# A third PSUM bank in the expert loop, rounded slot weights, later LayerNorm rows, an earlier selection turn

### What is the reference?

```python
x = layer_norm(alpha * x + mix, ln1_g[l], ln1_b[l])
...
def step(acc, blk):
    tok, w, e = blk
    xb = hp[tok]
    y = (jax.nn.silu(xb @ w_gate[e]) * (xb @ w_up[e])) @ w_down[e]
    return acc.at[tok].add(y * w[:, None]), None
```

### What does the change do?

- The two-bank rotations of the gather and of the combine move: the gather alternates between `swing[1]` and `ps_proj[0]`, the combine between `swing[1]` and `ps_proj[1]`. `swing[0]` is left to the transposes of `hidden` and of `select` and to the slot weights. The first quad's own gather, before the loop, keeps the old banks. The waits around the transposes go with it.
- The slot weights are matmuls with the rounded `select` as stationary operand and with `quad_w` as a rounded part and its remainder, eight columns, in place of float32 matmuls of four columns. VectorE makes the remainder with one more subtract for each quad, and adds the two parts with a reduce where it copied before.
- The fetch of the LayerNorm 1 rows `ln_g` and `ln_b` (and of the router bias) waits for six more units of the output projection.
- In the first quad the transposes of `select` stand ahead of those of `hidden`.

```diff
         job_first = at("job_first", [P, MAX_JOBS], I32, 197.125)
-        quad_w = at("quad_w", [P, TT, 4], F32, 197.25)
-        slot_w = at("slot_w", [P, 2], F32, 197.28125)
+        quad_w = at("quad_w", [P, TT, 2, 4], F32R, 197.25)
+        slot_w = at("slot_w", [P, 2], F32, 197.3125)
...
-        def gather_swing(t):
-            return t % 2 if t < 4 else (t + 1) % 2
+        first_banks = [swing[(t if t < 4 else t + 1) % 2] for t in range(8)]
+        quad_banks = [swing[1], ps_proj[0][:, :]] * 4
+        rows_banks = [swing[1], ps_proj[1][:, :]] * 4
+        job_banks = swing * 4
...
@@ -596,6 +596,7 @@
             pool.wait_ge(s_mm, BASE_OUT)
             pool.dma_start(acc[:, :, :], x2.rearrange("(a p) c -> p a c", p=P)).then_inc(s_xr, 16)
             pool.wait_ge(s_mlo, 4)
+            pool.wait_ge(s_mm, BASE_OUT + 6)
             pool.dma_start(ln_g[:, :], ln1_g.to_broadcast([P, D])).then_inc(s_lnp, 16)
             pool.dma_start(ln_b[:, :], ln1_b.to_broadcast([P, D])).then_inc(s_lnp, 16)
             pool.dma_start(bias_b[:, :], router_bias.to_broadcast([P, E])).then_inc(s_bias, 16)
...
@@ -810,7 +811,7 @@
             def take_spread(n):
                 act.wait_ge(s_spread, n + 1)
-                nc.scalar.activation(spread_t[:, :, :], swing[1].rearrange("p (k c) -> p k c", k=2),
+                nc.scalar.activation(spread_t[:, :, :], swing[int(is_first(n))].rearrange("p (k c) -> p k c", k=2),
                                      ACT.Copy).then_inc(s_spreadt, 1)
             def take_rows(p, k):
...
             def quad(q):
                 silu(2 * q, 0)
+                if is_first(q):
+                    take_spread(q)
                 take_hidden(2 * q)
-                take_spread(q)
+                if not is_first(q):
+                    take_spread(q)
                 take_rows(2 * q, 0)
                 silu(2 * q + 1, 1)
-                take_gathered(q + 1, 0)
+                take_gathered(q + 1, 0, quad_banks)
                 take_hidden(2 * q + 1)
-                take_gathered(q + 1, 4)
+                take_gathered(q + 1, 4, quad_banks)
                 take_rows(2 * q + 1, 1)
             quads(act, quad)
...
@@ -1245,21 +1249,26 @@
                 if turned:
                     dve.wait_ge(s_spread, q)
+                w = weight[:, :, bass.ds(4 * q, 4)]
+                nc.vector.tensor_copy(quad_w[:, :, 0, :], w).then_inc(s_select, 1)
                 for tt in range(TT):
                     nc.vector.tensor_tensor(select[:, tt, :].rearrange("p (a s) -> p a s", a=4),
                                             slot_of[:, tt, bass.ds(4 * q, 4)].unsqueeze(2).to_broadcast([P, 4, SLOTS]),
                                             iota_slot[:, 0:SLOTS].unsqueeze(1).to_broadcast([P, 4, SLOTS]),
                                             ALU.is_equal).then_inc(s_select, 1)
-                nc.vector.tensor_copy(quad_w[:, :, :], weight[:, :, bass.ds(4 * q, 4)]).then_inc(s_select, 1)
-            def weights_of_slots(q):
+                dve.wait_ge(s_select, 4 * q + 1)
+                nc.vector.tensor_tensor(quad_w[:, :, 1, :], w, quad_w[:, :, 0, :].bitcast(F32), ALU.subtract
+                                        ).then_inc(s_select, 1)
+            def weights_of_slots(q, bank):
                 dve.wait_ge(s_wmm, q + 1)
                 for k in range(2):
                     for a in range(2):
                         rows = slice(a * SLOTS, (a + 1) * SLOTS)
-                        nc.vector.tensor_copy(slot_w[rows, k:k + 1], swing[1][rows, 4 * k + 2 * k + a:4 * k + 2 * k + a + 1]
-                                              ).then_inc(s_slotw, 1)
+                        parts = bank[rows, 8 * k:8 * k + 8].rearrange("p (h e) -> p e h", h=2)
+                        nc.vector.tensor_reduce(slot_w[rows, k:k + 1], parts[:, 2 * k + a, :], AX_X, ALU.add
+                                                ).then_inc(s_slotw, 1)
             def product(p, k):
...
@@ -1277,13 +1286,13 @@
                     nc.vector.tensor_tensor(y_lo[k][:, cols], y_half[half][:, :], y_hi[k][:, cols].bitcast(F32),
                                             ALU.subtract).then_inc(s_ylo, 1)
-            def add_up(n, tt):
+            def add_up(n, tt, banks):
                 for c in range(4):
                     u = n + 4 * tt + c
                     dve.wait_ge(s_comb, u + 1)
                     cols = acc[:, tt, c * 512:(c + 1) * 512]
-                    nc.vector.tensor_tensor(cols, swing[(c + tt) % 2], cols, ALU.add).then_inc(s_acc, 1)
+                    nc.vector.tensor_tensor(cols, banks[4 * tt + c], cols, ALU.add).then_inc(s_acc, 1)
             def select_job(i):
...
@@ -1649,34 +1662,30 @@
             shared_in(1, 0).then_inc(s_shgu, 1)
             shared_in(1, 1).then_inc(s_unit, 1)
-            def gather_part(q, first, n=4):
+            def gather_part(q, first, n, banks):
                 for t in range(first, first + n):
-                    if t >= 2 and t != 5:
-                        pe.wait_ge(s_xt, 8 * q + (t - 1 if t < 4 else t - (1 if t < 6 else 1)))
+                    if t >= 2:
+                        pe.wait_ge(s_xt, 8 * q + t - 1)
                     for a in range(2):
                         c = (2 * t + a) * P
                         for i, (h, tt) in enumerate(((h_hi, 0), (h_hi, 1), (h_lo, 0), (h_lo, 1))):
-                            ins = pe.matmul(swing[gather_swing(t)][:, a * TOK:(a + 1) * TOK], h[:, tt, c:c + P],
+                            ins = pe.matmul(banks[t][:, a * TOK:(a + 1) * TOK], h[:, tt, c:c + P],
                                             select[:, tt, :], start=(i == 0), stop=(i == 3))
                     ins.then_inc(s_gathered, 1)
-            def slot_weights(q):
-                pe.wait_ge(s_xt, 8 * q + 7)
+            def slot_weights(bank):
                 for k in range(2):
                     for tt in range(TT):
-                        ins = pe.matmul(swing[1][:, 4 * k:4 * k + 4], select[:, tt, k * P:(k + 1) * P].bitcast(F32),
-                                        quad_w[:, tt, :], start=(tt == 0), stop=(tt == TT - 1))
+                        ins = pe.matmul(bank[:, 8 * k:8 * k + 8], select[:, tt, k * P:(k + 1) * P],
+                                        quad_w[:, tt, :, :], start=(tt == 0), stop=(tt == TT - 1))
                 ins.then_inc(s_wmm, 1)
-            pe.wait_ge(s_select, 3)
+            pe.wait_ge(s_select, 4)
             pe.wait_ge(s_hlo, 2)
-            gather_part(0, 0)
+            gather_part(0, 0, 4, first_banks)
             pe.wait_ge(s_shhid, 2)
             pe.wait_ge(s_xt, 3)
             for f in range(FT):
...
@@ -1721,10 +1731,17 @@
                     ins = pe.transpose(swing[0][:, f * P:(f + 1) * P], hidden[:, f * P:(f + 1) * P], ident[:, :])
                 ins.then_inc(s_hturned, 1)
-            def turn_select(k, tt):
-                return pe.transpose(swing[1][:, k * TOK + tt * P:k * TOK + (tt + 1) * P],
+            def turn_select(k, tt, bank):
+                return pe.transpose(bank[:, k * TOK + tt * P:k * TOK + (tt + 1) * P],
                                     select[:, tt, k * P:(k + 1) * P].bitcast(F32), ident[:, :])
+            def turn_selects(bank):
+                for k in range(2):
+                    for tt in range(TT):
+                        ins = turn_select(k, tt, bank)
+                ins.then_inc(s_spread, 1)
             def down(p, j, landed, count, by_chunk=False, more=False):
...
@@ -1747,19 +1764,17 @@
                         ins.then_inc(s_rowchunk, 1)
                 ins.then_inc(s_unit, 1)
-            def combine(n, tt, pairs):
+            def combine(n, tt, pairs, banks):
                 for c in range(4):
                     u = n + 4 * tt + c
-                    if c >= 2:
+                    if 4 * tt + c >= 2:
                         pe.wait_ge(s_acc, u - 1)
-                    elif tt and c == 0:
-                        pe.wait_ge(s_acc, u)
                     i = 0
                     for k in range(pairs):
                         for y in (y_hi[k], y_lo[k]):
-                            ins = pe.matmul(swing[(c + tt) % 2], spread_t[:, k, tt * P:(tt + 1) * P], y[:, c * 512:(c + 1) * 512],
+                            ins = pe.matmul(banks[4 * tt + c], spread_t[:, k, tt * P:(tt + 1) * P], y[:, c * 512:(c + 1) * 512],
                                             start=(i == 0), stop=(i == 2 * pairs - 1))
                             i += 1
                     ins.then_inc(s_comb, 1)
...
@@ -1779,18 +1794,14 @@
                     pe.wait_ge(s_slotw, 4 * (q + 1))
                     pe.wait_ge(s_yhi, 2 * p)
                     pe.wait_ge(s_ylo, 2 * p)
-                    combine(8 * (q - 1), 0, 2)
-                    pe.wait_ge(s_acc, 8 * (q - 1) + 3)
+                    combine(8 * (q - 1), 0, 2, rows_banks)
+                if is_first(q):
+                    turn_selects(swing[1])
```

(97 more changed lines are left out.)

### What did one profiled run look like?

The page is one execution under the profiler, slowest core; times in us unless marked ns, Lnnn a source line. Parts: engine busy times, 40 slices in busy tenths (PEclk is TensorE's granted clock), DMA queues, the critical chain, the costliest instruction groups (busy, mean ns, idle before and its releaser), DMA issues.

```text
span 2276.2 us, 34624 instructions
## 1 busy us (share of the span) xinstructions
PE 2228.0 (98%) x14218; PEld 1704.3 (75%) x14218; DVE 1042.0 (46%) x1311; ACT 703.4 (31%) x782; POOL 49.1 (2%) x56
## 2 busy tenths in 40 slices
PE   8999999999999999999999999999999999999997
PEld 7888888888888888888888666666666666666663
DVE  5444559986575666666663322222122111221224
ACT  4334443334444444444424111111111111111112
POOL 0000000000000000000100000000000000000000
PEclk9999999999999999999999999999999999999999
DMA  8555455555355555555755899999999999999994
GB/s 262 187 181 185 148 171 177 185 170 185 113 186 182 185 185 186 186 186 182 256 194 222 338 421 422 422 422 419 417 418 413 414 415 413 410 416 415 418 410 187
DMA packets 250666, 643.37 MB, mean 283 GB/s; under 512 B 5173, under 2 KB 185397, under 8 KB 198378
## 3 DMA queue, kind: packets, MB, share of 16 engines
q1 hardware_dynamic: 249578, 635.61, 73.2%
q0 software_dynamic: 880, 6.32, 0.7%
q10 hardware_dynamic: 144, 0.52, 0.1%
HBM read 640.34 MB, written 2.10 MB: 282 GB/s over the span
## 4 chain that ended last, share of the span: by engine, by line
PE 94%; DVE 3%; DMA 1%; ACT 1%; issue 1%; DVEq 0%; SPq 0%; ACTq 0%
PE ps_proj L1494 22%; PE ps_proj L1711 20%; PE ps_proj L1495 11%; PE ps_s L1744 10%; PE ps_t L1664 6%; PE ps_t L1762 6%; PE ps_s L1485 4%; PE ps_s L1487 2%; PE ps_t L1468 2%; PE ps_s L1468 2%; PE ps_proj L1623 1%; DMA raw<-in_w_out_dram 1%; PE ps_t L1469 1%; PE ps_s L1469 1%; PE ps_t L1528 1%
## 5 line engine op out<-in xcount | busy, mean ns | idle before, releaser
L1494 PE MATMUL ps_proj<-x_both,w_both 128*128 128x512 f32 x2144 | 758.8, 399 | 0.0
L1495 PE MATMUL ps_proj<-x_both,w_both 128*128 128x256 f32 x2144 | 601.8, 281 | 0.0
L921 DVE TENSOR_TENSOR w_both<-raw,w_both 128x2048 fp32r<-128x2048 f32 x196 | 472.3, 2410 | 210.3 <-ACT w_both L640 209.9
L1494 PEld LDWEIGHTS ps_proj<-x_both,w_both 128*128 128x128 f32 x2144 | 402.7, 188 | 99.1
L1711 PE MATMUL ps_proj<-ring,xt 128*64 128x256 f32 x4224 | 461.5, 379 | 0.0
L1711 PEld LDWEIGHTS ps_proj<-ring,xt 128*64 128x64 f32 x4224 | 305.1, 137 | 164.9 <-issue 19.0
L1495 PEld LDWEIGHTS ps_proj<-x_both,w_both 128*128 128x128 f32 x2144 | 405.0, 189 | 0.1
L640 ACT ACTIVATE w_both<-raw 128x2048 fp32r<-128x2048 f32 x196 | 373.7, 1910 | 90.6 <-PE ps_proj L1495 44.6
L1744 PE MATMUL ps_s<-ring,ht 128*64 128x512 f32 x1056 | 233.9, 595 | 0.1
L1269 DVE SCALAR_TENSOR_TENSOR hidden<-ps_proj,slot_w,gate_sig 128x256 f32<-128x256 f32 x33 | 16.0, 484 | 354.8 <-ACT gate_sig L802 344.0
L1277 DVE TENSOR_TENSOR y_lo<-ps_s,y_hi 128x1024 fp32r<-128x1024 f32 x64 | 75.4, 1219 | 222.1 <-ACT y_hi L820 222.1
(11 more groups left out here) (279 smaller groups left out, 2040.8 us busy)
## 6 DMA issues: line engine op xcount, KB each, us to landing
raw<-in_w_in_dram SPq DMA_DIRECT2D x79, 2048.0 KB, 8.5
ring<-in_w_gate_dram SPq DMA_DIRECT2D x64, 2048.0 KB, 12.7
ring<-in_w_up_dram SPq DMA_DIRECT2D x64, 2048.0 KB, 15.9
ring<-in_w_down_dram SPq DMA_DIRECT2D x64, 2048.0 KB, 9.7
raw<-in_w_branch_dram SPq DMA_DIRECT2D x12, 2048.0 KB, 7.9
raw<-in_w_out_dram SPq DMA_DIRECT2D x8, 2048.0 KB, 8.2
ring<-in_w_gate_dram SPq DMA_DIRECT2D x4, 1024.0 KB, 11.0
ring<-in_w_up_dram SPq DMA_DIRECT2D x4, 1024.0 KB, 14.3
```

The costliest lines, as they stand in the source:

```text
L921: nc.vector.tensor_tensor(split_lo(u, w), raw_half(u, w), split_hi(u, w).bitcast(F32), ALU.subtract).then_inc(s_lo, 1)
L1494: pe.matmul(sums[:, :], hi[:, t, :], x_both[:, :, t, :], start=(t == 0), stop=False)
L1495: ins = pe.matmul(sums[:, 0:TOK], lo[:, t, :], x_hi[:, t, :], start=False, stop=(t == KT - 1))
```

### What were the times without the change?

| | before |
|---|---|
| median of 3 runs | 2267.52 us (2263.24 to 2269.39) |
| profiled execution, its span | 2277.95 us, 2276.2 us |
| TensorE busy | 98% of the span |
| VectorE, ScalarE busy | 46%, 31% |
| TensorE share of the chain that ended last | 94% |
| granted TensorE clock, mean | 0.997 |
| DMA rate in slices 24 to 27 of 40 (56.9 us each) | 421, 422, 422, 422 GB/s |
| DMA rate in slices 31 to 39 of 40 | 413, 414, 415, 413, 410, 416, 415, 418, 410 GB/s |
| issues of the first gate load of one pair, the next, and the one after | at 1500.73, 1531.09 and 1561.48 us |
| gate and up of a pair, 128 matmuls on TensorE | 13.98 us (four units of 3.5 us) |

### What was expected?

The prediction took TensorE to set the expert stage's pace, with weight transfers close behind. Savings of 23 us there, 2 us from LayerNorm rows and 0.5 us from the first quad sum to 25.5 us: 2242 us, range 2234 to 2254.

### Did it help?

The edit saved 1.1% of the run time.

The kernel after takes 2239.05 us (median of five, 2236.77 to 2253.93) against 2267.52 us before (median of five as well): ratio 0.9888, 95% interval 0.9855 to 0.9922, so 1.1% faster. Timed in a second set of runs it took 2241.06 us against 2269.33 us, ratio 0.9872 (0.9834 to 0.991). The profiled execution took 2253.93 us, 24.0 us less than the profiled one of before.

What follows compares the result with a forecast made beforehand.

Steps and rivals of the forecast that it cites:

- TensorE's saving in a quad: Expert stage: two gaps at the transposes shrink by 0.8 and 0.6 us, slot weights by 0.45 us; 1.85 us a quad.
- The cap by the weight transfers: Expert stage: transfers need 29.85 us a pair, TensorE would need 29.45; of 29 us saved, 23 count.
- The stock of loaded weights: Expert stage: up loads land 7 us ahead of need, lasting some seventeen pairs; then 0.5 us a pair saved, not 0.9.
- The smaller parts: Ahead of the experts and in the first quad: 2 us from later LayerNorm rows, 0.5 us from the earlier selection.
- The LayerNorm rows: Ahead of the experts: fetched later, they no longer share DMA engines with an output weight; 2 us of a 2.5 us wait.
- The first quad's selection turned ahead of the hidden rows: First quad: the selection's transposes fill a wait for the hidden rows, saving 0.5 us.
- The forecast way to a slower kernel: LayerNorm rows collide with the last output weights, stalling TensorE, expert stage at transfer pace: about 2276 us; chance of slower 0.03.

Runs made afterwards that it cites:

- the kernel after once more: The kernel after with no edit, run again on another chip, against the kernel before: 2241.06 us, ratio 0.9872.

### Why was the prediction right?

**What the gain is made of.** The kernel became 28 us faster in the timed medians (2267.52 to 2239.05 us; ratio 0.9888, 0.9855 to 0.9922) and 23.1 us faster in the profiles between the first output-weight load and the first output store (called the tail here). Of these 23.1 us, 21.0 lie in the expert loop from its third pair on and 2.1 ahead of that. The main cause is that TensorE no longer stands idle around the transposes in each quad of experts (four experts, walked as two pairs): with a PSUM bank of their own for these, the second half of the combine starts 0.14 us after the transposes of the hidden rows, not 1.01 us, and that of the gather 0.14 us, not 0.84 us. With only these waits put back, the kernel took 2254.0 us, ratio 0.9946 to the kernel before, with 60.2 us a quad against 58.6. With the waits gone and only the slot weights in float32 as before, it took 2240.7 us, and the loop took 890.2 us, against 890.3 with both savings and 911.4 before: closing the gaps is enough for the whole gain of the loop.

**The forecast of 2242 us** was in its range of 2234 to 2254 us and 3 us from the median. It rested on four terms. How close it came is in part luck: the terms add up to 25.5 us, the profiles show 23.1, and the medians differ by 28.5, of which no term explains the last 5.

1. *TensorE's saving in a quad, forecast 1.85 us (0.8, 0.6, 0.45).* Mechanism right, the saving 16% larger. The quad went from 60.75 to 58.60 us, 2.15 us less, as long as weights were there. From start to end the combine with its transposes shrank from 8.91 to 7.99 us, the gather from 8.70 to 7.95 us, the slot weights from 0.88 to 0.44 us. The two gaps gave 1.6 to 1.7 us, not 1.4. The forecast left 0.22 us for the transposes in each gap, where 0.14 us remained; that is 0.16 us, and the rest is a few hundredths of a microsecond at several matmul starts.

2. *The cap by the weight transfers, forecast 29.85 us a pair; of 29 us saved on TensorE 23 arrive.* Right. Late in the expert stage a quad takes 59.68 us, 29.84 us a pair, at 422 GB/s. With the transfers cut by one twelfth (the second expert's last half of up not fetched), TensorE kept 58.59 us a quad to the end, and from the first gate load near 1285 us to the output store the kernel was another 13.6 us shorter (timed: 2231.8 us). The same cut in the kernel before changed nothing, ratio 1.0 (0.9979 to 1.0021), with 981.2 us in the same stretch either way. So before, TensorE alone set the pace, and after, the transfers set it for most of the stage. Over the thirty pairs between the first gate issue near 1285 us and that of the job after the loop, the loop went from 911.4 to 890.3 us, 21.0 us less, where 23 were forecast (for thirty-one pairs) and TensorE by itself could have had 32.

3. *The stock of loaded weights, forecast 7 us that last seventeen pairs.* Too large, and it made the forecast for the loop 2 us too large. TensorE waited for a weight for the first time near 1555 us, after nine pairs. The step that failed was to take the slack from the old schedule: an up load had 26.9 us between its issue and its use before (a pair of 30.4 us less one unit of 3.5), but a pair of 29.3 us leaves only 25.8, because closing the gaps shortened that very interval. And the landing time of 19.3 us was read too late in the stage: the up loads issued from 1290 to 1320 us landed after 21.0 us before and 20.9 us after. That leaves 4.9 us, used up at 0.54 us a pair (29.84 less 29.30). The totals agree: the cap alone, 0.54 us for each of thirty pairs (30.38 less 29.84), gives 16.2 of the 21.0 us, so the stock gave 4.8.

4. *The smaller parts.* The LayerNorm rows, forecast 2 us: with these fetched as early as before, one output weight landed after 16.7 us, not 10.8, TensorE waited 3.4 us once, and the tail was 2.8 us longer, in a part that scatters by 1.0 us. Right. The first quad's selection turned ahead of the hidden rows, forecast 0.5 us: nothing, as far as the traces show; no run has it alone. The path there is hidden rows, their transposes, ScalarE's copy, down. TensorE's single wait of 1.1 us became two of 0.5 us. Before, the transposes of the selection had filled the time of the copy; moved ahead, they fill another hole of the same chain. The issue of the first down load comes 9.17 us after that of the first up load in either kernel (1271.90 to 1281.07 us before, 1268.89 to 1278.06 us after). The forecast counted the wait that is filled and not the one that opens.

Timeline of the kernel before at that place: start us, us, engine, line, operation.

```profile
1276.42 0.44 PE L1721 MATMUL ps_t<-ident,hidden 128*128 128x128 f32 x2 [1.11 <-DVE hidden L1269]
...
1276.70 0.60 PE L1726 MATMUL ps_t<-ident,select 128*128 128x128 f32 x4
...
1276.90 0.39 ACT L807 ACTIVATE ht<-ps_t 128x256 f32<-128x256 f32 x1 [1.15 <-PE ps_t L1721]
```

The same of the kernel after.

```profile
1272.23 0.66 PE L1736 MATMUL ps_t<-ident,select 128*128 128x128 f32 x4
...
1273.41 0.44 PE L1731 MATMUL ps_t<-ident,hidden 128*128 128x128 f32 x2 [0.53 <-DVE hidden L1278]
...
1273.89 0.38 ACT L808 ACTIVATE ht<-ps_t 128x256 f32<-128x256 f32 x1 [0.37 <-PE ps_t L1731]
...
1274.37 6.19 PE L1761 MATMUL ps_s<-ring,ht 128*64 128x512 f32 x27 [0.52 <-issue]
```

**The parts do not add up, because of the cap.** With the slot weights alone in float32 again the kernel took 2240.7 us, the tail was the same within 0.4 us, and TensorE's waits for weights fell from 8.4 to 3.3 us. With the gaps alone reopened, the pair was still shorter than before, 30.11 against 30.38 us, which over thirty pairs is 8 us. Of this the rounded slot weights are 6.6 us (0.44 us in each of fifteen quads); the rest, 0.09 us a quad, was not traced. So the gaps alone save 21 us in the loop, the slot weights alone some 7 us, and both together 21 us. The same edit is worth 7 us where TensorE sets the pace and nothing where the transfers do.

**The forecast way to a slower kernel** was a new collision of the LayerNorm rows with the last output weights. The rows were issued at 1140 us, the longest landing of an output weight was 10.8 us, and TensorE had no wait in the output projection. The 2276 us named for that case had no sum behind it.

**Open.** The timed medians differ by 28.5 us (28.3 in the second set of runs), the profiles by 24.0 us as a whole and 23.1 us in the tail. The profiles' figure is within the interval of the ratio (17.7 to 32.9 us from 1 minus 0.9922 and 0.9855, times 2267.52), and the mixer stage, which the change does not touch, scatters by more than the 4 to 5 us in question. That it accounts for them is likely and not shown.

### What carries over to other kernels?

Before summing up what one engine will save, work out the pace of the next resource from how its queue behaves: here the time to landing fell by 0.5 us a pair at a constant 422 GB/s, and that gave the cap to within 0.01 us a pair (closer than two medians can be trusted; the 12.58 MB of a pair divided by the rate give 29.8 us as well), while a DMA share of 1.00 in both regimes said nothing. Take the slack from the new schedule and from the first loads of the stage, since closing a gap also shortens the interval in which a load must land. When two savings lie under one cap, test each by itself before keeping both: the second one may buy only waiting time.

### What did the runs show of the hardware that was not expected?

A matmul's own idle time understates the cost of late weights. The kernel after shows 8.4 us of waits on the matmuls for up weights, but taking the lateness away, by transferring one twelfth less, shortened the stretch from the first gate load near 1285 us to the output store by 13.6 us; the weight loads of the same line show more. Waits of TensorE's weight loads in the kernel after from 1000 to 2240 us.

```profile
PEld ps_proj L1721 <- DMA ring<-in_w_up_dram: 19.2, 24, 1.3
```

The true cost lies between the two.

The float32 slot-weight matmuls take twice the time of the rounded ones (0.89 against 0.44 us for the same eight columns), and the trace has eight records for four matmuls. The Trainium skill, page "FP8 and Floating Point Precision", section "TensorE Precision Notes", says that true float32 takes four passes; the trace shows a factor of two over the rounded form at this narrow shape.

The mixer stage, which the change does not touch, scatters by more than half of the effect. The first output-weight load was issued between 1064.23 and 1079.41 us in eight profiled executions of code that is the same up to there. The scatter is in the pace of TensorE's matmuls, at one granted clock: from 900 to 1060 us the matmuls of 512 columns take 399 ns on the mean in three of the profiles (the kernels before and after, and the kernel after once more), and 907 or 908 matmuls fit; in the other five they take 391 ns, and 925 fit. The granted clock is 1.00 and TensorE is busy throughout in all eight. One execution can have both paces: the kernel after with the lighter transfers has 399 ns from 100 to 300 us and 391 ns from 700 us on. The expert loop does not share it, with quads equal to 0.03 us. What sets the pace was not found.
